# One instruction or two for the lower parts of a weight chunk, in a two-block kernel on one core

### What does this kernel compute?

```python
proj = h @ w_in[l]                                   # first block
mixed = jnp.concatenate([attn, ssm], axis=-1) @ w_out[l]
u = causal_depthwise_conv(h @ w_ffn_up[l], ffn_conv_w[l], ffn_conv_b[l])
...
x = x + jnp.concatenate([y_rwkv, y_attn], axis=-1) @ w_out[l]   # second block
u = jnp.take(u_tab, ec, axis=0)
act = jax.nn.gelu(jnp.einsum('cd,ckd->ck', hc, u), approximate=False) * gc
vv = jnp.take(v_tab, ec, axis=0)
return jnp.einsum('ck,ckd->cd', act, vv)
```

### What does the change do?

`lower` no longer calls `lower_part` twice. It waits until ScalarE has rounded both halves, forms the lower parts of all columns in one instruction, and raises `lo_done` by two at its end. Direct calls of `lower_part` stay.

```diff
             def lower(c, it, nk=DT, whole=0):
-                for part in range(2):
-                    lower_part(c, it, part, nk, whole)
+
+                dve.wait_ge(hi_done, it * 4 + (2 * c + 2 - 2 * whole))
+                nc.vector.tensor_tensor(w_lo[c % 2][:, 0:nk * P], raw[c % 2][:, 0:nk * P],
+                                        w_hi[c % 2][:, 0:nk * P].bitcast(F32), ALU.subtract).then_inc(lo_done, 2)
```

### Where does the old version spend its time?

How to read it: one execution, slowest core, us unless ns; L and a number is a source line. 1 busy time by engine, 2 the same in 40 slices (tenths; PEclk the granted TensorE clock), 3 DMA queues, 4 the chain that set the end, 5 groups by cost and what they waited for, 6 DMA issues and landing times.

```text
span 3654.9 us, 70257 instructions
## 1 busy us (share of the span) xinstructions
PE 3493.8 (96%) x24838; PEld 2997.8 (82%) x24838; DVE 2475.1 (68%) x4324; ACT 1600.4 (44%) x2512; POOL 36.4 (1%) x49
## 2 busy tenths in 40 slices
PE   8999899999999899888888998999999999999998
PEld 6888788888888777777777886888888888888887
DVE  6766686767777777666656699656565656565676
ACT  5445544444444455433334214535353535353543
POOL 0000000000000000000000001000000000000000
PEclk9999999999999999999999999999999999999999
DMA  5545455555565444300025444565656556565554
GB/s 197 170 139 168 143 187 180 184 165 192 175 196 168 158 139 146 124 12 9 20 87 173 139 145 180 184 212 186 209 188 202 196 194 204 189 208 187 200 195 149
DMA packets 165849, 593.81 MB, mean 162 GB/s; under 512 B 18448, under 2 KB 26768, under 8 KB 164432
## 3 DMA queue, kind: packets, MB, share of 16 engines
q1 hardware_dynamic: 159744, 559.12, 47.0%
q0 software_dynamic: 5968, 32.77, 2.4%
HBM read 572.68 MB, written 18.87 MB: 162 GB/s over the span
## 4 chain that ended last, share of the span: by engine, by line
PE 87%; DVE 8%; ACT 2%; issue 1%; DMA 1%; DVEq 0%; SPq 0%; ACTq 0%; POOLq 0%
PE bank L572 50%; PE bank L573 25%; PE bank L908 5%; PE bank L1192 2%; DVE hot_row L2731 1%; DVE hot_col L2726 1%; DVE w_lo L1863 1%; PE bank L593 1%; DVE proj L2421 1%; PE bank L879 0%; ACT w_hi L1263 0%; PE bank L853 0%; PE bank L1229 0%; DMA gates<-g_stage 0%; DVE acc L1929 0%
## 5 line engine op out<-in xcount | busy, mean ns | idle before, releaser
L572 PE MATMUL bank<-h_two,w_hi 128*128 128x512 f32 x5360 | 1903.8, 400 | 48.7 <-DVE h_two L1921 20.3
L573 PE MATMUL bank<-h_two,w_lo 128*128 128x256 f32 x5360 | 1503.5, 280 | 0.0
L1863 DVE TENSOR_TENSOR w_lo<-raw,w_hi 128x1024 fp32r<-128x1024 f32 (+1 forms) x1054 | 1227.8, 1184 | 230.9 <-ACT w_hi L1263 229.0
L1263 ACT ACTIVATE w_hi<-raw 128x1024 fp32r<-128x1024 f32 (+1 forms) x1054 | 1045.6, 1024 | 537.8 <-PE bank L573 501.5
L572 PEld LDWEIGHTS bank<-h_two,w_hi 128*128 128x128 f32 x5360 | 1010.3, 188 | 302.5 <-issue 39.3
L573 PEld LDWEIGHTS bank<-h_two,w_lo 128*128 128x128 f32 x5360 | 1015.5, 189 | 1.1 <-issue 0.7
L572 PE MATMUL bank<-p_two,w_hi 128*128 128x512 f32 x1792 | 631.3, 394 | 3.1 <-DVE acc L1888 2.0
L573 PE MATMUL bank<-p_two,w_lo 128*128 128x256 f32 x1792 | 506.7, 283 | 0.0
L572 PEld LDWEIGHTS bank<-p_two,w_hi 128*128 128x128 f32 x1792 | 336.5, 188 | 85.0 <-DVE p_two L2745 5.6
L573 PEld LDWEIGHTS bank<-p_two,w_lo 128*128 128x128 f32 x1792 | 336.9, 188 | 0.0
L1884 DVE TENSOR_TENSOR acc<-acc,bank 128x256 f32 x192 | 80.8, 421 | 374.6 <-PE bank L573 374.6
(11 more groups left out here) (376 smaller groups left out, 3072.1 us busy)
## 6 DMA issues: line engine op xcount, KB each, us to landing
raw<-in_u_tab SPq DMA_DIRECT2D x256, 512.0 KB, 4.2
raw<-in_v_tab SPq DMA_DIRECT2D x256, 512.0 KB, 4.3
raw<-in_w_up SPq DMA_DIRECT2D x176, 512.0 KB, 4.5
raw<-in_w_in SPq DMA_DIRECT2D x174, 512.0 KB, 3.9
raw<-in_w_out SPq DMA_DIRECT2D x64, 512.0 KB, 4.3
raw<-in_w_down SPq DMA_DIRECT2D x64, 512.0 KB, 3.6
raw<-in_w_pq SPq DMA_DIRECT2D x32, 512.0 KB, 4.6
gates<-g_stage POOLq DMA_DIRECT2D x16, 896.0 KB, 5.2
```

Source lines behind the costliest of these rows:

```text
L572: nc.tensor.matmul(o[:], wh, pair.rearrange("p a t -> p (a t)"), start=(k == 0), stop=False)
L573: last = nc.tensor.matmul(o[:, T:2 * T], wl, pair[:, 0, :], start=False, stop=(k == nk - 1))
L1263: nc.scalar.activation(w_hi[c % 2][:, at:end], raw[c % 2][:, at:end], ACT.Copy).then_inc(hi_done, 1)
L1863: nc.vector.tensor_tensor(w_lo[c % 2][:, at:end], raw[c % 2][:, at:end], w_hi[c % 2][:, at:end].bitcast(F32), ALU.subtract).then_inc(lo_do ...
```

### What were the times without the change?

| what | value |
|---|---|
| median of three runs | 3653.31 us |
| profiled execution, its span | 3656.95 us, 3654.9 us |
| TensorE matmul busy | 3493.8 us (96%) |
| VectorE busy | 2475.1 us (68%) |
| ScalarE busy | 1600.4 us (44%) |
| lower parts (`w_lo`, L1863), 1054 instructions | 1227.8 us, mean 1184 ns |
| roundings (`w_hi`, L1263), 1054 instructions | 1045.6 us, mean 1024 ns |
| from one copy of a bank to the next in a first expert layer (2501.54 to 2507.19 us) | 5.65 us |
| matmuls busy from 2498 to 2592 us | 93.86 of 94.00 us, granted clock 1.00 |
| chain that ended last | TensorE 87%, VectorE 8%, ScalarE 2% |

### Did it help?

The kernel now needs 2.0% more time.

The changed kernel takes 3733.44 us (median of four runs, 3729.86 to 3737.6) against 3654.18 us: a ratio of 1.0203, 95% interval 1.0189 to 1.0218, or about 79 us more. The profiled execution took 3732.56 us with a span of 3730.5 us, against 3656.95 and 3654.9: 75.6 us more of span, which the two traces let us place.

The account below looks back on a forecast made before the run. TensorE was taken to bound the kernel where the change acts; 40 to 48 us in the first expert layers and 6 to 8 in the output projections made about +50 us: 3702 us, range 3688 to 3716, slower 92%.

Parts of the forecast that it names:

- the first expert layers: In the first expert layers: 0.35 to 0.45 us more per chunk, over 7 x 16 chunks 40 to 48 us.
- the output projections: In the first and second output projections: TensorE waits for later lower parts, 6 to 8 us together.
- the query projection: In the query projection: taken to keep its slack, so no time was added.
- a turn of 6.0 to 6.1 us in series: In a first expert layer: VectorE and ScalarE work in series, 6.0 to 6.1 us per chunk against 5.65.
- 0.4 us per pair of chunks: In the first output projection: the next chunk begins 0.4 us later in each of 7 pairs.
- something more: In the second output projection: an unsized extra loss, inside the 6 to 8 us for both output projections.
- The saving of about 0.07 us per chunk: On VectorE: one fixed instruction cost less per chunk, an estimated 0.07 us, off an engine that idles ahead of that work.
- The up projection: In the up projection: taken to keep its slack, so no time was added.
- The rival: Banks and buffers hold enough slack that TensorE never waits; small savings at stage borders, 3650 us; within 0.2% got 5%.

### Why was the prediction too low?

The prediction had the direction and the main place right and the size wrong: +50 us with an upper end of 3716 us, against 3733.44. Its sum had 40 to 48 us for the first expert layers and 6 to 8 for the output projections. Between the two profiled executions, 75.6 us apart, these took 47.8 and 14.4, and two terms that the sum had at nothing took 7.3 (the chunks behind each expert layer) and 2.4 (the query projection).

**The main cause of the measured time** is that the lower parts begin behind the second rounding in the first expert layers. There ScalarE's gelu and roundings already wait for VectorE's add and gated product; with the lower parts waiting for both roundings, the two engines work one after the other, 6.05 to 6.16 us a turn, and TensorE, which needs 5.65, waits at every chunk. With that late start alone, in two instructions with two releases, the kernel took 1.0137 of the time before; with the joined instruction in the first expert layers alone it took 1.0146; with the joined instruction everywhere and only the roundings moved ahead of the gelu, the turn was 5.65 us again and the whole kernel 1.0052. With the halves starting as before and only their release put off to the end of the second, it took 1.0021. The 2048-column instruction itself costs nothing in the turns of 5.65 us: it runs 2.29 us where two halves take 2.36. The Trainium skill, Perfetto Trace Analysis, section Optimizing Scalar/DVE Operations, names both sides: larger operations help where the engine is saturated, and where it is not but makes others wait, "breaking up instructions may allow work to be completed sooner". This case's traces agree: VectorE was 68% busy, and two pieces, the first of which starts before the second rounding ends, are worth 79 us.

**The expert layers: a border was left out.** The prediction worked out a turn of 6.0 to 6.1 us in series and multiplied the excess, 0.35 to 0.45 us, by 7 x 16 chunks: 40 to 48 us (the product is 39 to 50). Inside the layers that held: 47.8 us. But it stopped at the layer's last chunk. The first two chunks of the second layer that follows had their lower parts made by the same late ring, and its first chunk also needs the last gated lower part; TensorE's waits for that one grew from 5.6 to 12.3 us. That is about 1 us per layer, 7.3 us in all, which the sum did not have.

**The output projections: mis-sized.** The prediction put 0.4 us per pair of chunks into the first, "something more" into the second, 6 to 8 us together. They took 4.8 and 9.6. In the first, the wait was counted from just ahead of the next bank copy, but TensorE could have started its next matmul 0.19 us ahead of that copy (388.56 against 388.75 in the trace after). For the second no row had been read. There ScalarE's roundings also stand behind the update of x and its squares, so that TensorE started about 1.1 us later per pair and not 0.4. The query projection was taken to keep its slack, and lost 2.4 us at its start.

**A wait was priced as its length.** Each wait at the head of a chunk also makes the first pair of matmuls slower, 0.45 us for 0.35, so that 0.1 us comes on top of every wait, 0.7 us over the seven pairs of a projection. In the expert layers the turn of the two engines sets the pace, and the longer chunk shows where the bank copy arrives late for the add: every second turn is 6.16 and not 6.05 us.

**What was right.** The saving of about 0.07 us per chunk is there (the next instruction starts 2.21 us after the joined one, 2.28 after the first of two halves) and is worth nothing on the path. The Trainium skill, VectorE: DVE Perf Modes, section The TRN2 errata, says that such operations pay a fixed extra cost per instruction, so that one large tile pays it once. The trace agrees in the 0.07 us, and shows that it is not the cost that counts here. The up projection kept its slack, as was said, but for one wait of 1.3 us at its third chunk: over the whole feed-forward part the matmuls end 0.5 us later relative to its start. The rival, that buffers and banks hold enough slack, is refuted for the first expert layers, the output projections and the start of the query projection, and nearly true of the up projection.

The 75.6 us between the two profiled spans leave 3.7 us outside the named stretches. Of these, 1.5 go with 3.4 us at a granted clock of 0.50 (1.2 GHz) that only the profile after shows there; the rest was not traced further.

### What carries over to other kernels?

Before two instructions on a partly idle engine are joined, follow the ring that they stand in: what the joined one waits for, what waits for its end, and whether that comes back to its own start within the time of one tile on the bounding engine. A half that can run beside its producer's second half takes that half's length off the ring; here it was worth 1 us of work per chunk, against 0.07 us for one instruction less. Count the borders of a stage as well as its turns, and read rows of every stage that the changed helper serves.

### What did the runs show of the hardware?

The slower restart was not expected: after a wait of TensorE for lower parts, the first pair of a 512-column and a 256-column matmul took 0.45 us from start to start of the next pair, and later ones 0.35. The trace of the changed kernel suggests a reason: in the steady stream a tile's weights begin to load while the previous matmul runs (a load at 2532.58 us beside a matmul that started at 2532.57), and after the wait the first weight load and the first matmul are shown with the same start, 2532.24, the matmul lasting 0.50 us and not 0.40. The Trainium skill, TensorE: Matmul & The Clock Gate, section Step-by-step: what each phase is for, says that the next tile's weights load while this tile's matmul runs. The trace agrees in the stream; that the 0.1 us is the load with no matmul to hide behind was not shown, since no run varied this by itself.

The same chunk of 32 matmuls, with the granted clock at 1.00, ran in 5.55 us in the first of the seven expert layers and in 5.65 in the other six before the change. With only the release put off, the first layer ran at 5.65 as well and the query projection at 5.55, where the kernel before had 5.65. A difference of 1 to 2 us in one stage between two traces can thus come without a wait; what decides between the two speeds stays open.
